# Filter taps and a weight difference moved into the recurrence, and the decay put on the new values

**Profile.** One profiled execution on the slowest core, in us unless ns is written; L12 is line 12 of the kernel. 1 busy time (PEld: TensorE's weight loads), 2 busy tenths in 40 slices (PEclk: granted clock), 3 DMA queues, 4 the chain that ended last, 5 costly groups with the idle time before them and its releaser, 6 DMA issues. The chain is left out here.

```text
span 1477.5 us, 19136 instructions; the slowest of 8 cores (1464.6 to 1477.8 us)
## 1 busy us (share of the span) xinstructions
PE 1274.8 (86%) x7127; PEld 1091.0 (74%) x7127; DVE 854.2 (58%) x1716; ACT 593.5 (40%) x1397; POOL 270.9 (18%) x172
## 2 busy tenths in 40 slices
PE   2999999999999999994977869797988788886775
PEld 1788888888888888873846758677777777776655
DVE  5432255226522553245676887879787879797723
ACT  4344333443343334342234453636262534453322
POOL 1311112111211121103343321111111111111103
PEclk9999999999999999996979889999999989997778
DMA  7502211222113211214112221212121212121002
GB/s 205 87 29 60 58 43 38 42 58 54 41 29 72 59 31 42 45 44 136 57 58 52 56 74 32 69 33 68 33 59 42 54 33 68 33 69 26 11 29 86
DMA packets 75139, 81.77 MB, mean 55 GB/s; under 512 B 30848, under 2 KB 59656, under 8 KB 74792
## 3 DMA queue, kind: packets, MB, share of 16 engines
q1 hardware_dynamic: 75048, 80.55, 21.6%
HBM read 70.31 MB, written 10.22 MB: 55 GB/s over the span
## 5 line engine op out<-in xcount | busy, mean ns | idle before, releaser
L556 PE MATMUL bank<-h_hi,w_hi 128*128 128x512 f32 x672 | 275.7, 410 | 5.5 <-POOL w_lo L2087 5.5
L556 PE MATMUL bank<-h_hi,w_lo 128*128 128x512 f32 x672 | 265.5, 395 | 0.0
L556 PE MATMUL bank<-h_lo,w_hi 128*128 128x512 f32 x672 | 264.4, 393 | 0.0
L2087 POOL TENSOR_TENSOR w_lo<-w_raw,w_hi 128x1024 fp32r<-128x1024 f32 (+1 forms) x64 | 149.9, 2344 | 615.8 <-ACT w_hi L1728 615.8
L1168 DVE SCALAR_TENSOR_TENSOR arena<-bank,arena 128x384 f32<-128x384 f32 (+2 forms) x96 | 51.6, 538 | 250.7 <-PE bank L627 250.4
L556 PEld LDWEIGHTS bank<-h_hi,w_hi 128*128 128x128 f32 x672 | 128.0, 190 | 29.3 <-issue 6.2
L556 PEld LDWEIGHTS bank<-h_hi,w_lo 128*128 128x128 f32 x672 | 127.4, 190 | 28.1
L556 PEld LDWEIGHTS bank<-h_lo,w_hi 128*128 128x128 f32 x672 | 128.0, 190 | 22.8
L1728 ACT ACTIVATE w_hi<-w_raw 128x1024 fp32r<-128x1024 f32 (+1 forms) x88 | 89.9, 1025 | 73.0 <-PE bank L556 43.4
L1393 DVE SCALAR_TENSOR_TENSOR arena<-arena,conv_w 128x1024 f32<-128x1024 f32 (+1 forms) x96 | 108.0, 1125 | 2.9
L1765 ACT ACTIVATE arena<-bank 128x512 f32<-128x512 f32 (+1 forms) x96 | 50.3, 524 | 147.8 <-PE bank L639 147.4
(11 more groups left out here) (239 smaller groups left out, 2458.9 us busy)
## 6 DMA issues: line engine op xcount, KB each, us to landing
w_raw<-d_wA SPq DMA_DIRECT2D x40, 512.0 KB, 4.0
w_raw<-d_wB SPq DMA_DIRECT2D x40, 512.0 KB, 3.8
arena<-d_xT SPq DMA_DIRECT2D x16, 512.0 KB, 8.1
arena<-gate_rows SPq DMA_DIRECT2D x24, 256.0 KB, 6.5
arena<-xch SPq DMA_DIRECT2D x8, 528.0 KB, 4.6
xch<-arena SPq DMA_DIRECT2D x4, 528.0 KB, 7.0
xch<-arena SPq DMA_DIRECT2D x8, 264.0 KB, 5.6
arena<-bias_copies SPq DMA_DIRECT2D x16, 128.0 KB, 6.9
```

The source lines that it names most:

```text
L556: mm = pe.matmul(ps_proj[n][:, :], wt, ht, start=(r == 0), stop=(r == per - 1))
L2087: pool.tensor_tensor(w_lo[:, b, 0:n], w_raw[:, b, 0:n], w_hi[:, b, 0:n].bitcast(F32), ALU.subtract).then_inc(w_lo_done, 1)
```

**Starting point.**

| | before |
|---|---|
| time, median of 3 | 1482.83 us (1479.93 to 1483.69) |
| profiled execution, its own time | 1479.61 us |
| its span, slowest core (all: 1464.6 to 1477.8) | 1477.8 us |
| granted TensorE clock, mean of that core | 0.934 |
| TensorE, VectorE, ScalarE, GpSimd busy | 86%, 58%, 40%, 18% |
| TensorE idle for VectorE ahead of the recurrence's L994 (last `fin_out`), 900 to 1400 us | 19.8 us in 6 waits, longest 3.3 |
| TensorE idle for VectorE's right-hand sides (L1558) ahead of L994, same stretch | 12.1 us in 10 waits, longest 1.6 |

**Reference program.**

```python
qkv = jax.nn.silu(centred_conv(proj[..., :3 * DN_WIDTH], conv_w))      # 5 taps per channel
q, k = l2_normalize(q) * DN_HEAD_DIM ** -0.5, l2_normalize(k)
beta = jax.nn.sigmoid(b)
g = -jnp.exp(A_log) * jax.nn.softplus(a + dt_bias)                     # gc: its sums in a chunk
sol = triangular_solve(A, rhs, lower=True, unit_diagonal=True)         # per chunk and direction
k_dec = kc * jnp.exp(g_last[..., None] - gc)[..., None]

def step(state, xs):                                                   # one chunk
    v_new = u_i - w_i @ state
    out = qd_i @ state + qk_i @ v_new
    state = state * jnp.exp(gl_i) + k_dec_i.T @ v_new
    return state, out
```

**Patch.** Of the five taps of the values' filter for the next head, taps 0 and 1 go ahead of the first two second-row sums, taps 2 and 3 behind the recurrence's first state copies, and tap 4 into its step 1. The split of a weight goes to step 1. The small token factors follow the last merge. The keys are no longer scaled by GpSimd: ScalarE writes the new values twice where both are needed, once decayed (`v_dec`, read by the state's matmul) and once plain or scaled by beta (`v_new`, read by the output's matmul). The unscaled keys get a second buffer.

```diff
@@ -299,11 +300,9 @@
         raw_end = used[0]
         z_silu = take(2, OWN)
         sq_q = raw_q[:, 0:OWN]
-        kdec_f = take(IN_CH - 1, P)
-        kdec_b = take(NC, P)
         vv_f = take(IN_CH, P)
         vv_b = take(NC, P)
-        nat_k = take(NC, P)
+        nat_k = take(2, NC, P)
         cv_q = take(OWN)
         kT2 = take(2, NC, P)
         qT = take(IN_CH, P)
...
@@ -960,7 +958,7 @@
                 pe.wait_ge(fin_out, G0 + UNIT_GROUPS)
                 pe.wait_ge(vv_out, h + 1)
                 pe.wait_ge(vb_out, h * 2 + 2)
-                pe.wait_ge(kdec_done, h * 2 + 2)
+                pe.wait_ge(nat_out, h * 2 + 2)
                 kT = kT2[:, h % 2, :, :]
 
 
...
@@ -996,13 +994,14 @@
                                   start=True, stop=True).then_inc(vn_made[d], 1)
                     fill(i, 1)
                     for d, c in ends(i):
-                        pe.wait_ge(vn_out[d], turns(h, d) + i + 1)
                         if i < LAST[d]:
-                            pe.matmul(psum[6 + d][:, P:2 * P], (kdec_f, kdec_b)[d][:, c, :], v_new[:, d, :],
+                            pe.wait_ge(vd_out[d], moves(h, d) + i + 1)
+                            pe.matmul(psum[6 + d][:, P:2 * P], nat_k[:, h % 2, c, :], v_dec[:, d, :],
                                       start=True, stop=True).then_inc(ds_made[d], 1)
                     for d, c in ends(i):
                         if c < IN_CH:
                             own = c % OWN_CH
+                            pe.wait_ge(vn_out[d], h * IN_CH + (i if d == FWD else i - OUT_CH) + 1)
                             pe.matmul(o_bank[:, own * P:(own + 1) * P], qkt[:, unit_of(c, d), :], v_new[:, d, :],
                                       start=(i == 0), stop=(d == BWD and c < OWN_CH),
                                       skip_group_check=True).then_inc(od_made[d], 1)
...
@@ -1421,6 +1420,9 @@
                                   ALU.mult).then_inc(token_step, 1)
                 dve.tensor_tensor(t[:, BETA_R2, :], gate_h[:, BETA, BWD, :], t[:, R2, :],
                                   ALU.mult).then_inc(token_step, 1)
+                dve.wait_ge(token_step, T + 5)
+                dve.tensor_tensor(t[:, KDX_R2, :], gate_h[:, KDX, BWD, :], t[:, BETA_R2, :],
+                                  ALU.mult).then_inc(token_step, 1)
 
 
             def token_norms(h):
...
@@ -1503,12 +1505,10 @@
                             convolve(h + 1, 1)
                     if g == 1 and h:
                         gate_outputs(h - 1)
+                if more:
+                    convolve(h + 1, 2, 0, 2)
                 for g in range(2):
                     add_rows(g, second_made, 6, second_out)
-                if h and more:
-                    split(B0 + 4 * (h + 2) + 1, 1)
-                if more:
-                    convolve(h + 1, 2, 0, 2)
                 for g in range(UNIT_GROUPS):
                     dve.wait_ge(fin_made, G0 + (g + 1))
                     u = slice(4 * g, 4 * g + 4)
...
@@ -1526,11 +1526,8 @@
                     mv.then_inc(fin_out, 1)
                     if g == 0:
                         add_rows(2, second_made, 6, second_out)
-                    if more and g == 0:
-                        convolve(h + 1, 2, 2, 2)
-                    elif more and g == 1:
-                        token_factors(h + 1)
                 if more:
+                    token_factors(h + 1)
                     for half in range(2):
                         make_low(h + 1, half)
 
...
@@ -1538,8 +1535,12 @@
                 def background(i, part):
                     if not more:
                         return
-                    if i == 0 and part:
+                    if (i, part) == (0, 1):
+                        convolve(h + 1, 2, 2, 2)
+                    if (i, part) == (1, 0):
                         convolve(h + 1, 2, 4, 1)
+                    if h and (i, part) == (1, 1):
+                        split(B0 + 4 * (h + 2) + 1, 1)
                     if more > 1:
                         for step, which in SPLIT_STEPS:
                             if (step, 0) == (i, part):
...
@@ -1873,9 +1874,10 @@
 
             def take_keys(h, half):
                 act.wait_ge(nat_turned, h * 4 + (half + 1))
-                if h:
-                    act.wait_ge(kdec_done, h * 2)
-                act.activation(nat_k[:, 4 * half:4 * half + 4, :], psum[half].rearrange("p (c t) -> p c t", c=4),
+                if h > 1:
+                    for d in range(DIRS):
+                        act.wait_ge(ds_made[d], moves(h - 1, d))
+                act.activation(nat_k[:, h % 2, 4 * half:4 * half + 4, :], psum[half].rearrange("p (c t) -> p c t", c=4),
                                ACT.Copy)
                 for c in range(4):
                     n = 4 * half + c
...
@@ -1977,12 +1979,17 @@
                                            scale=gate_h[:, EG, d, c:c + 1]).then_inc(qs_out[d], 1)
                     for d, c in ends(i):
                         act.wait_ge(vn_made[d], turns(h, d) + (i + 1))
-                        if d == BWD:
+                        if i < LAST[d]:
+                            act.activation(v_dec[:, d, :], psum[4 + d][:, 0:P], ACT.Copy,
+                                           scale=(gate_h[:, KDX, FWD, c:c + 1],
+                                                  tokens(h)[:, KDX_R2, c:c + 1])[d]).then_inc(vd_out[d], 1)
+                    for d, c in ends(i):
+                        if d == FWD:
+                            act.activation(v_new[:, d, :], psum[4 + d][:, 0:P],
+                                           ACT.Copy).then_inc(vn_out[d], 1)
+                        elif c < IN_CH:
                             act.activation(v_new[:, d, :], psum[4 + d][:, 0:P], ACT.Copy,
                                            scale=tokens(h)[:, BETA_R2, c:c + 1]).then_inc(vn_out[d], 1)
-                        else:
-                            act.activation(v_new[:, d, :], psum[4 + d][:, 0:P],
-                                           ACT.Copy).then_inc(vn_out[d], 1)
                     if more > 1 and i == OUTER_DECAYS_AT:
                         decays(h + 2, IN_UNITS, OUT_CH)
                     if more and i == SILU_V_AT:
...
@@ -2129,14 +2135,6 @@
                 if fill and h == 0:
                     for i in range(2, 4):
                         split(B0 + 4 * (h + 1) + i, i % 2)
-                pool.wait_ge(nat_out, h * 2 + 2)
-                for d, kdec in enumerate((kdec_f, kdec_b)):
-                    n = kdec.shape[1]
-                    if h:
-                        pool.wait_ge(ds_made[d], moves(h, d))
-                    pool.tensor_tensor(kdec, nat_k[:, 0:n, :],
-                                       gate_h[:, KDX, d, 0:n].unsqueeze(2).broadcast_to([P, n, P]),
-                                       ALU.mult).then_inc(kdec_done, 1)
                 if fill and h == 0:
                     split(B0 + 4 * (h + 1) + 4, 0)
                 if h + 1 < DH:
```

More of the change, by code:

```diff
@@ L75 @@
 GSGN, EG, KDX, EGL, NBETA, COEF, BETA = range(7)
-NORM, R2, RBETA, NB_FWD, NB_BWD, COEF_R2, BETA_R2 = range(7)
-TOKEN_STEPS = 7
+NORM, R2, RBETA, NB_FWD, NB_BWD, COEF_R2, BETA_R2, KDX_R2 = range(8)
+TOKEN_STEPS = 8
 O_STEPS = 6
@@ L293, in program @@
         v_new = take(DIRS, P)
+        v_dec = take(DIRS, P)
         orms = take(OWN_CH)
@@ L463, in program @@
         fin_out = sem("fin_out")
-        kdec_done = sem("kdec_done")
         osq_step = sem("osq_step")
@@ L475, in program @@
         rows_copied_out = sem("rows_copied_out")
-        ks_made, qs_made, qs_out, r_out, vn_made, vn_out, ds_made, od_made, st_out = (
+        ks_made, qs_made, qs_out, r_out, vn_made, vn_out, vd_out, ds_made, od_made, st_out = (
             [sem(f"{n}{d}") for d in range(DIRS)]
-            for n in ("ks_made", "qs_made", "qs_out", "r_out", "vn_made", "vn_out", "ds_made", "od_made", "st_out"))
+            for n in ("ks_made", "qs_made", "qs_out", "r_out", "vn_made", "vn_out", "vd_out", "ds_made", "od_made", "st_out"))
         W_FREE = 2
@@ L1430, in token_norms @@
                 dve.tensor_tensor(t[:, NORM, :], t[:, NORM, :], t[:, RBETA, :], ALU.mult).then_inc(token_step, 1)
-                dve.wait_ge(token_step, T + 6)
+                dve.wait_ge(token_step, T + 7)
                 dve.tensor_tensor(t[:, RBETA, :], t[:, RBETA, :], gate_h[:, BETA, FWD, :],
@@ L2113, in front @@
             def front(h, fill):
-                gate_h = head_gates(h)
                 pool.wait_ge(low_done, h * 2 + 2)
```

**Effect.** Change in run time: +2.4%.

| | before | after |
|---|---|---|
| time, median | 1482.09 us (4 runs) | 1516.55 us (4 runs, 1514.62 to 1520.11) |
| ratio, 95% interval | | 1.0243 (1.0215 to 1.0271): slower |
| profiled execution, its own time | 1479.61 us | 1518.04 us |
| its span, slowest core | 1477.8 us (core 5) | 1514.8 us (core 0; core 5: 1503.2) |
| granted TensorE clock of that core | 0.934 | 0.909 (core 5: 0.930) |

What follows compares the result with a forecast made beforehand. The prediction took VectorE to set the pace ahead of each recurrence, with TensorE cutting the gain off. 2.5 + 1.5 - 0.3 - 0.2 = 3.5 us in seven heads, 24, plus 2 for clock: 1482.8 - 26 = about 1457 us, range 1446 to 1470.

Steps and rivals of the forecast that it cites:

- The merges ahead of the recurrence get 2.5 us shorter per head: Ahead of each recurrence: split and taps leave VectorE's path, next head's products end near 1115.4, 2.5 us earlier per head.
- The moved taps and the split land in steps where VectorE has time, with 0.3 us of loss: Recurrence steps 0 and 1: VectorE idle over a third of the time, so moved work loses only 0.3 us.
- Keys no longer scaled by GpSimd give 1.5 us per head, less 0.2 for ScalarE's copies: Recurrence's tail: VectorE operation takes 0.33 us, not 1.86, returning about 1.5 us per head; 0.2 allowed for ScalarE's copies.
- Sum: 26 us: Whole kernel: 3.5 us for each of seven heads, 24 us, plus perhaps 2 us from the clock.
- The 2 us for a better clock: TensorE's clock: it falls less while TensorE idles, perhaps 2 us gained.
- The slower case: Recurrence: copies delay output matmuls 24 us, taps and split delay first right-hand sides 27; about 1508 us, half 1490; chance 0.03.

**Why the prediction was wrong.**

I forecast 1457 us, and the kernel took 1516.55. The main cause of the slowdown is one consequence of the moved split that the prediction did not follow. The split of the values' weight frees a buffer, and the sync queue waits for that buffer before it loads the next weight tile. Behind this load in the same queue stand the stores and the load of the 32 x 32 blocks that the next head's substitution on VectorE works on. Moved into step 1 of the recurrence, the split ends 9 us after the blocks are ready, and the blocks then still take a store and a load, 8.8 us from the split's end to the substitution. VectorE and behind it TensorE stand still for that, VectorE 50.9 us in six heads. With the split put back alone the kernel took 1460.89 us; with the split left in step 1 and only the sync queue's load moved behind the blocks it took 1461.9 us; with the split moved alone in the kernel before it took 1532.3 us against 1485.2.

Point by point:

- *The merges ahead of the recurrence get 2.5 us shorter per head.* This held nearly in size where it was looked at. With the split put back, the split's start and the end of the next head's products lie 9.8 us apart in one head (1029.28 to 1039.09), against 12.0 before (1105.92 to 1117.94), so 2.2 us less. TensorE's wait for the last sum fell from 19.8 us to 4.7 in the kernel after. It was right that TensorE's last merge cuts the gain off: VectorE idles about 2 us for it. In the kernel's time it came out smaller: the moved taps and token factors are worth 12.0 us beyond the decay, 1.7 per head in seven heads, where the sum had 2.5 - 0.3 = 2.2.
- *The moved taps and the split land in steps where VectorE has time, with 0.3 us of loss.* This is the step that failed, for the split alone. As a cost of VectorE's own time the 0.3 us were enough for the split: with the queue reordered the split in step 1 costs nothing measurable (1461.9 us against 1460.9). But I looked only at who reads the split's result, and not at who waits for its input to be free. The loss was about 9 us in each of six heads (55.7 us between the changed kernel and the one with the split put back, measured on two occasions), and 47 us in all for the split moved alone. VectorE's wait is 8.5 us per head of that. TensorE's lower clock behind the wait (0.68 granted over 9.4 us of full work, after 7.2 us of idling) would add to it; this was read from the trace and not isolated.
- *Keys no longer scaled by GpSimd give 1.5 us per head, less 0.2 for ScalarE's copies.* The decay alone measured 12.3 us, where the sum had 1.5 - 0.2 = 1.3 us in seven heads, 9.1. The operation that had taken 1.86 us beside GpSimd's scaling takes 0.32 without it. The trace of before has this collision at the end of seven heads' recurrences and a longer one, 1.95 us, ahead of the first, which the sum left out. TensorE's wait for right-hand sides in the recurrence fell with it, from 12.1 us in 10 waits to 2.9 in 3. ScalarE's second copies cost little: TensorE's waits for ScalarE ahead of the matmul that makes the new values were 6.1 us in 16 waits before and 6.6 in 17 with the decay alone, and ahead of the one that updates the state 3.9 us in 8 and 5.0 in 13.
- *Sum: 26 us.* Without the queue's wait the change is worth 24 us (1485.2 to 1460.9), ratio 0.9833 (0.9807 to 0.986). That it lies so near 26 is in part luck: the decay gave 3 us more than its term and the merges 3 us less. The 2 us for a better clock were not isolated by any run.
- *The slower case.* The sum of this case has a slip: half of its 51 us of losses gives 1482 us and not about 1490. The way that I named, output matmuls held up by the copies and first right-hand sides delayed by the taps, did not come: in one head of the changed kernel (1044 to 1056 us, core 0), TensorE's matmuls that make the new values of step 1, and the output matmuls behind them, started without a wait. The loss came in step 2, through a wait that I had not listed, and the 0.03 that I gave to slower was much too low for a change that moves an instruction which frees a buffer.

The collision with GpSimd can be read beside the Trainium skill, page "SBUF — State Buffer", section "Who interferes with whom": a VectorE instruction with two inputs in SBUF contends with a GpSimd instruction that reads SBUF, not with one that only writes it, and the port pair that the two share is an exclusive lock. The traces agree. Before, the VectorE operation that met GpSimd's scaling of 1.90 us took 1.86 us. With the split put back, the substitution's first operation met a GpSimd operation with the masks (1.09 us, it starts 0.12 us earlier) and took 1.01 us; with the queue reordered the same operation fell into GpSimd's zeroing and took 0.19. GpSimd's rows with the split put back:

```profile
1046.48 1.09 POOL L2116 TENSOR_TENSOR arena<-arena,masks 128x512 f32<-128x512 f32 x1 [5.94 <-DMA arena<-gate_rows]
1047.51 1.83 POOL L2133 MEMSET arena<- 32x384 f32 x4
```

On the queue, the Trainium skill, page "DMA: Bandwidth & Descriptors", rules for kernel authors, advises to issue a DMA early and wait for it late. The traces agree with the sense of it: the blocks' round trip was hidden behind steps 0 and 1 as long as it was issued when the products ended, and was bare when it was issued 9.7 us later.

**What to carry to other kernels.**

Before an instruction is moved into idle time of its engine, list what its completion releases, freed buffers as well as results, and for each waiter read what stands behind it in its own program: an in-order DMA issuer that waits for a buffer holds up every transfer behind it, however unrelated. A load that has slack should stand behind a store and a load that have none; here that reorder of one load was worth as much as undoing the move. A change with two good parts and one bad one looks like a failure as a whole, so undo its parts one at a time before it is thrown away.

**What the runs showed of the hardware that was not expected.**

In the profiled execution of the kernel after, cores 0, 1, 6 and 7 had a granted clock of 0.907 to 0.912 and spans of 1510.0 to 1514.8 us, the others 0.923 to 0.930 and 1503.2 to 1509.2 us. The same stretch on core 0 and on core 2 of this execution:

```profile
1076.00:1099.50 23.50, 23.49 (x127) 20.77 (x126) 18.73 (x54) 9.99 (x21) 0.00 (x0) 0.81 0.14 41
```

```profile
1076.00:1099.50 23.50, 21.76 (x147) 18.99 (x145) 21.16 (x60) 10.85 (x27) 0.00 (x0) 1.00 0.24 65
```

Core 0 is granted 0.81 and its 512-wide matmuls start 0.26 us apart; core 2 is granted 1.00, and there they start 0.23 us apart. Cores 1, 6 and 7 show 0.81 as well, cores 3, 4 and 5 show 1.00. On this the Trainium skill, page "TensorE: Matmul & The Clock Gate", section "Seeing it yourself", describes a current limiter that takes a whole die to 13/16 of the clock, 81.2%. The figure agrees with the 0.81; that it takes the die does not, as cores 0 and 1 had it here and cores 2 and 3 of the same die did not. It isn't the cause of the slowdown: TensorE's wait for the late right-hand sides of step 2 is 7.42 us on core 0 and 7.50 on core 2, and an execution of this kernel in which no core was under 0.919 took 1514.62 us, 32 us more than before.
